# A streaming encoder: rows move in 14 transfers with a step between partitions, and the blocks of a tile take another order

### What does this kernel compute?

```python
h = jnp.einsum('bsd,de->bse', x, w_in)                     # 1024 -> 6 * 512
u, v, ga, bv, bg, gb = jnp.split(h, ...)
u = jax.nn.gelu(u, approximate=False)
v = layer_norm(jax.nn.gelu(v, approximate=False), a_ln_g, a_ln_b)
y_a = u * spatial_gating(v, a_ws, a_bias) * jax.nn.silu(ga)   # chunks of 128 positions, 8 heads
a = bv * jax.nn.sigmoid(bg)
c, new_hist = depthwise_causal_conv(conv_hist, a, b_conv_w, b_conv_b)   # width 31
y_b = jax.nn.silu(layer_norm(c, b_ln_g, b_ln_b)) * jax.nn.silu(gb)
y = jnp.einsum('bse,ed->bsd', jnp.concatenate([y_a, y_b], axis=-1), w_out)
x_new = layer_norm(ALPHA * x + y, post_ln_g, post_ln_b)
```

### What does the change do?

The channel order over partitions is changed on the host (w_in, w_out, taps and vectors permuted), so that the halves of a pair lie on every second partition. The shuffle takes eight transfers of 32 partitions into every fourth partition of Sb, and two that copy the even partitions of Sb, shifted by one column, to the odd ones; the unshuffle takes four. TensorE's order becomes bg, bv, v, u, ga, conv half, out half, conv half, out half, statistics, gb, sgu; the other engines follow it. The layer-1 sample unit moves from the end to the middle of its layer. The residual is loaded one unit later in the program, after the shuffle, and the norms of three of four output tiles go behind the normalisation of the convolution.

```diff
         self.T = sum(k for _, k in segs)
+
+
+def out_js(un, part):
+    return range(2 * part, min(2 * part + 2, un.nj))
 
 
 class Ring:
...
     for l in range(DEPTH):
         for t in range(n_tiles + 1):
-            if t == ((n_seq // 2) * tiles_per_seq if l == 0 else n_tiles):
+            if t == (n_seq // 2) * tiles_per_seq:
                 units.append(Unit(len(units), l, n_tiles, False, True, True, 1, NS, n_tiles * TT,
                                   [(DEC_SEQ * s, DEC_SEQ) for s in range(n_samp)], list(range(n_samp))))
             if t < n_tiles:
...
             for q in range(4):
-                for R in range(2):
-                    b0 = 16 * (4 * R + q)
-                    for o in range(2):
-                        src = a2T[b0:b0 + 16, o].rearrange("p m c -> p (m c)")
-                        for d in range(2):
-                            p0 = 64 * R + 32 * d + 16 * o
-                            dst = Sb[p0:p0 + 16, 4 * q:4 * q + 4, :].rearrange("p m c -> p (m c)")
-                            e.dma_start(out=dst[:, 0:1087], in_=src[:, d:d + 1087]).then_inc(s_sb[q // 2], 16)
+                for o in range(2):
+                    e.dma_start(out=Sb[2 * o::4, 4 * q:4 * q + 4, :].rearrange("p m c -> p (m c)"),
+                                in_=a2T[32 * q:32 * q + 32, o].rearrange("p m c -> p (m c)")).then_inc(s_sa[q // 2], 16)
+            for h in range(2):
+                e.wait_ge(s_sa[h], 64 * (n + 1))
+                e.dma_start(out=Sb[1::2, 8 * h:8 * h + 8, :].rearrange("p m c -> p (m c)")[:, 0:2175],
+                            in_=Sb[0::2, 8 * h:8 * h + 8, :].rearrange("p m c -> p (m c)")[:, 1:2176]).then_inc(s_sb[h], 16)
...
-                for j in range(4):
-                    for o in range(2):
-                        b0, p0 = 16 * (2 * j + rr), 32 * j + 16 * o
-                        e.dma_start(out=cU[b0:b0 + 16, 2 * o * T:2 * (o + 1) * T],
-                                    in_=cT[p0:p0 + 16, 2 * rr * T:2 * (rr + 1) * T]).then_inc(s_un, 16)
+                for o in range(2):
+                    e.dma_start(out=cU[rr::2, 2 * o * T:2 * (o + 1) * T],
+                                in_=cT[o::2, 2 * rr * T:2 * (rr + 1) * T]).then_inc(s_un, 16)
...
                 pe_in_block(e, un, "bg")
                 pe_in_block(e, un, "bv")
-                pe_in_block(e, un, "gb")
+                pe_v(e, un)
+                pe_in_block(e, un, "u")
                 if un.sample:
-                    pe_v(e, un)
-                    pe_in_block(e, un, "u")
                     pe_in_block(e, un, "ga")
+                    pe_in_block(e, un, "gb")
                     pe_out(e, units[n - 1], range(units[n - 1].nj))
                     pe_conv(e, un)
                     pe_sgu(e, un)
                     pe_stats(e, un)
                     continue
-                if n:
-                    if units[n - 1].sample:
-                        pe_out(e, units[n - 1], range(1))
-                        pe_v(e, un)
-                        pe_conv(e, un)
-                        pe_in_block(e, un, "u")
-                        pe_stats(e, un)
-                    else:
-                        for part in range(2):
-                            pe_out(e, units[n - 1], range(2 * part, 2 * part + 2))
-                            pe_conv(e, un, (part,))
-                        pe_v(e, un)
-                        pe_stats(e, un)
-                        pe_in_block(e, un, "u")
-                    pe_in_block(e, un, "ga")
-                else:
-                    pe_v(e, un)
-                    pe_in_block(e, un, "u")
-                    pe_conv(e, un)
-                    pe_in_block(e, un, "ga")
+                pe_in_block(e, un, "ga")
+                for part in range(2):
+                    pe_conv(e, un, (part,))
+                    if n:
+                        pe_out(e, units[n - 1], out_js(units[n - 1], part))
+                if n == 0:
                     pe_bias(e)
-                    pe_stats(e, un)
+                pe_stats(e, un)
+                pe_in_block(e, un, "gb")
                 pe_sgu(e, un)
             pe_out(e, units[-1], range(units[-1].nj))
...
         def act_unit(e, un):
             n = un.n
             act_bg(e, un)
-            act_gb(e, un)
+            act_v(e, un)
+            act_u(e, un)
+            act_vn(e, un)
             if un.sample:
-                act_cs(e, units[n - 1])
-                act_v(e, un)
-                act_u(e, un)
-                act_vn(e, un)
                 act_ga(e, un)
+                act_gb(e, un)
                 act_out(e, units[n - 1], range(units[n - 1].nj))
                 act_conv(e, un)
                 act_nav(e, un)
                 act_mean(e, un)
-                act_cs(e, un)
-                return
-            if n:
-                if units[n - 1].sample:
-                    act_out(e, units[n - 1], range(1))
-                    act_v(e, un)
-                    act_conv(e, un)
-                    act_u(e, un)
-                    act_vn(e, un)
-                    act_mean(e, un)
-                else:
-                    for part in range(2):
-                        act_out(e, units[n - 1], range(2 * part, 2 * part + 2))
-                        act_conv(e, un, (part,))
-                    act_v(e, un)
-                    act_mean(e, un)
-                    act_u(e, un)
-                    act_vn(e, un)
+            else:
                 act_ga(e, un)
-            else:
-                act_v(e, un)
-                act_u(e, un)
-                act_vn(e, un)
-                act_conv(e, un)
-                act_ga(e, un)
+                for part in range(2):
+                    act_conv(e, un, (part,))
+                    if n:
+                        act_out(e, units[n - 1], out_js(units[n - 1], part))
                 act_mean(e, un)
-            if n + 1 == NU or not units[n + 1].sample:
-                act_cs(e, un)
+                act_gb(e, un)
+            act_cs(e, un)
...
                 dve_bv(e, un)
+                dve_vbn(e, un)
+                dve_vshift(e, un)
                 if n:
-                    dve_yb(e, units[n - 1])
+                    dve_yb(e, prev)
...
+                elif prev.sample:
+                    dve_res(e, prev, 0)
+                    dve_csum(e, un)
+                else:
+                    dve_res(e, prev, 0)
+                    dve_res(e, prev, 1)
+                    dve_csum(e, un, (0,))
+                    dve_res(e, prev, 2)
+                    dve_csum(e, un, (1,))
+                    dve_res(e, prev, 3)
+                    dve_norm(e, prev, 0)
+                dve_rstd(e, un)
+                dve_cnorm(e, un, range(2))
                 dve_sgu(e, un)
+                dve_cnorm(e, un, range(2, 4))
+                if n and prev.sample:
+                    dve_norm(e, prev, 0)
+                elif n:
+                    for j in range(1, 4):
+                        dve_norm(e, prev, j)
...
             if n >= 2:
-                e.wait_ge(s_grp, pb.full((n - 2, "ga", 3)))
+                e.wait_ge(s_grp, pb.full((n - 2, "gb", 3)))
             src = xsT if un.sample else xpT[un.tile]
```

More of the change, by code:

```diff
@@ L123, in build_nc, with ring_out @@
     pb = Ring(NBANK)
-    def ring_out(p):
-        for i in range(2 * p.nj):
+    def ring_out(p, js):
+        for i in range(2 * js[0], 2 * js[-1] + 2):
             pb.add((p.n, "out", i), "D")
[L129 to L139, removed]
     for un in units:
         n = un.n
-        if un.sample:
-            ring_sample(un)
-            continue
         for m in range(4):
@@ L149, in build_nc @@
             pb.add((n, "bv", m), "D")
+        for j in range(un.nj):
+            pb.add((n, "v", j), "A")
         for m in range(4):
[L151 to L158, removed]
-            for m in range(4):
-                pb.add((n, "conv", CONV_ORDER[m]), "A")
-        if not v_first:
-            for part in range(2):
[L163 to L169, removed]
+            pb.add((n, "u", m), "A")
+        if un.sample:
+            for kind in ("ga", "gb"):
+                for m in range(4):
+                    pb.add((n, kind, m), "A")
+            ring_out(units[n - 1], range(units[n - 1].nj))
+            for r in CONV_ORDER:
+                pb.add((n, "conv", r), "A")
+            for m in range(4):
+                pb.add((n, "sgu", m), "D")
             pb.add((n, "mean", 0), "A")
             pb.add((n, "sq", 0), "D")
[L172 to L179, removed]
+            continue
         for m in range(4):
             pb.add((n, "ga", m), "A")
+        for part in range(2):
+            for r in CONV_ORDER[2 * part:2 * part + 2]:
+                pb.add((n, "conv", r), "A")
+            if n and out_js(units[n - 1], part):
+                ring_out(units[n - 1], out_js(units[n - 1], part))
         if n == 0:
@@ L184, in build_nc @@
                 pb.add(("bt", l), "D")
```

(166 more changed lines are left out.)

43 lines of the change are left out of this document (21 added, 22 removed).

### What does the profiler show before the change?

The page is one execution under the profiler, slowest core; times in us unless marked ns, Lnnn a source line. Parts: engine busy times, 40 slices in busy tenths (PEclk is TensorE's granted clock), DMA queues, the critical chain, the costliest instruction groups (busy, mean ns, idle before and its releaser), DMA issues.

```text
span 2326.1 us, 53119 instructions; the slowest of 8 cores (2297.3 to 2326.1 us)
## 1 busy us (share of the span) xinstructions
PE 2043.9 (88%) x18472; PEld 984.1 (42%) x18472; DVE 1323.6 (57%) x2370; ACT 1078.5 (46%) x2279; POOL 823.5 (35%) x1272
## 2 busy tenths in 40 slices
PE   6698999996879999998968999989899998989963
PEld 2344444443434444443434444444444444444431
DVE  2366655565546665554754556656555565655654
ACT  2355444454445544553444454554445455444542
POOL 1243343344324434443423333432333333233332
PEclk9799999998989999999989999999999999999976
DMA  9945654546545455456766444434344443434332
GB/s 161 174 124 130 145 115 117 130 117 143 112 98 133 122 141 144 106 127 147 163 145 150 117 109 122 123 98 123 95 113 105 119 118 105 123 93 115 99 94 67
DMA packets 183528, 283.86 MB, mean 122 GB/s; under 512 B 107680, under 2 KB 110496, under 8 KB 179424
## 3 DMA queue, kind: packets, MB, share of 16 engines
q1 hardware_dynamic: 165808, 229.31, 37.0%
q0 software_dynamic: 17456, 51.16, 13.5%
HBM read 140.40 MB, written 85.54 MB: 97 GB/s over the span
## 4 chain that ended last, share of the span: by engine, by line
SPq 34%; PE 29%; DVE 14%; issue 9%; DMA 8%; ACT 4%; POOL 1%; DVEq 0%; ACTq 0%; POOLq 0%
SPq L1075 16%; SPq L1086 13%; PE pb L363 10%; PE pb L465 9%; PE pb L375 5%; DMA cU<-cT 4%; SPq L1060 4%; PE pb L400 4%; ACT cT L520 2%; DMA Sb<-a2T 2%; DVE cT L831 2%; DVE st6v L813 2%; DVE cT L833 2%; DVE yT L706 2%; DVE xres L713 1%
## 5 line engine op out<-in xcount | busy, mean ns | idle before, releaser
L465 PE MATMUL pb<-w_o,yT 128*128 128x512 bf16 (+1 forms) x2080 | 484.3, 393 | 114.7 <-DVE yT L706 112.7
L465 PEld LDWEIGHTS pb<-w_o,yT 128*128 128x128 bf16 (+1 forms) x2080 | 206.2, 101 | 381.4 <-issue 162.3
L727 DVE SCALAR_TENSOR_TENSOR xres<-xres,pb 128x512 f32<-128x512 f32 (+1 forms) x260 | 175.8, 686 | 311.4 <-PE pb L465 311.3
L926 POOL TENSOR_TENSOR psc<-pst 128x2 f32<-128x2 f32 (+1 forms) x130 | 61.6, 474 | 764.2 <-ACT nt_a L531 764.2
L531 ACT ACTIVATE nt_a<-xres 128x512 bf16<-128x512 f32 (+1 forms) x260 | 164.3, 632 | 313.5 <-DVE xres L727 313.4
L553 ACT ACTIVATE sgb<-pb 128x512 f32<-128x512 f32 x128 | 76.5, 597 | 428.3 <-DVE yT L706 304.7
L961 POOL TENSOR_TENSOR tT<-tT,tmpa 128x512 f32<-128x512 f32 x128 | 167.3, 1335 | 273.8 <-ACT tmpa L617 273.8
L363 PE MATMUL pb<-xT,w_bg 128*128 128x512 bf16 (+1 forms) x1088 | 232.6, 373 | 25.3 <-DMA w_bg<-wb 18.8
L757 DVE SCALAR_TENSOR_TENSOR a2T<-tmpa,pb 128x512 bf16<-128x512 f32 x128 | 88.1, 690 | 288.0 <-PE pb L363 288.0
L375 PE MATMUL pb<-w_v,xT 128*128 128x512 bf16 (+1 forms) x1040 | 242.5, 393 | 0.0
L363 PE MATMUL pb<-xT,w_bv 128*128 128x512 bf16 (+1 forms) x1088 | 233.3, 373 | 10.4 <-DVE csq L841 8.5
(11 more groups left out here) (102 smaller groups left out, 2584.7 us busy)
## 6 DMA issues: line engine op xcount, KB each, us to landing
Sb<-a2T SPq DMA_DIRECT2D x1088, 34.0 KB, 2.0
xres<-xp SPq DMA_DIRECT2D x64, 512.0 KB, 7.0
cU<-cT SPq DMA_DIRECT2D x512, 64.0 KB, 2.5
x1f<-xres SPq DMA_DIRECT2D x64, 512.0 KB, 3.9
xres<-x1f SPq DMA_DIRECT2D x64, 512.0 KB, 5.9
yp<-xres SPq DMA_DIRECT2D x64, 512.0 KB, 3.5
x1b<-xres POOLq DMA_DIRECT2D x64, 256.0 KB, 5.4
xT<-xpT POOLq DMA_DIRECT2D x15, 1024.0 KB, 10.2
```

The lines of the kernel that those rows point to most:

```text
L465: ins = e.matmul(bank(key)[:un.pt, :], lhsT=yT[:, k, 128 * j:128 * j + un.pt], rhs=W["o0" if n2 == 0 else "o1"][:, k, :], start=(k == 0), ...
L727: e.scalar_tensor_tensor(out=xres[j][:PT, 512 * n2:512 * n2 + 512], in0=xres[j][:PT, 512 * n2:512 * n2 + 512], scalar=ALPHA, in1=bank(key) ...
```

### How fast was the old version?

| | before |
|---|---|
| time, median of 3 | 2336.49 us (2331.81 to 2382.62) |
| profiled execution: time / span | 2327.83 us / 2326.1 us |
| TensorE (PE) busy | 2043.9 us, 88% |
| VectorE / ScalarE / GpSimd busy | 1323.6 / 1078.5 / 823.5 us |
| granted TensorE clock, slowest core | 0.951 |
| chain that ended last | SPq 34%, PE 29%, DVE 14%, issue 9%, DMA 8% |
| hardware DMA queue | 165808 packets, 229.31 MB |

### Faster or slower?

New time over old: 0.9595, so faster.

The kernel after takes 2239.68 us (median of 4 runs, 2234.89 to 2241.94) against 2334.36 us before (median of 4 runs, one more than the table of before has): the ratio is 0.9595, with a 95% interval of 0.957 to 0.962. The forecast was 2190 us, between 2135 and 2285 us. The span of the profiled execution is 2233.3 us against 2326.1 us, 92.8 us less.

What follows compares the result with a forecast made beforehand. TensorE was taken to bound the kernel. Savings of about 60, 85 and some 20 us, against losses of 12 and 8 us, gave 145 us off 2336 us: 2190 us, between 2135 and 2285 us.

Steps and rivals of the forecast that it cites:

- TensorE bounds this kernel, with rounds of 61.5 us if nothing waits: Layer round between second output halves: 65.5 us, or 61.5 us without its 2.46 us wait and 1.56 us of slow running.
- The shuffle's 32 issues of 0.6 us do not fit into the 14 us that gb and an output half give: Convolution before the change: waits 65.2 us for shuffled rows, with 14 us to hide SyncE's 32 transfers of about 0.6 us.
- After the change the shuffle has v, u and ga, 21 us, to hide behind: Shuffle after the change: ten issues in two successive steps, with 21 us of TensorE work to hide behind.
- The unshuffle's issues lie on the chain to yT: Output product before: waits 112.7 us for yT; the chain, ending in 16 small unshuffle issues, has some 36 us to hide behind.
- Of 112.7 us of waits for yT about 60 go: Output product's waits: about 60 us saved; those round the two sample units and at the end stay.
- Of the 102 us of the convolution about 85 go: Convolution's waits: about 85 us saved, from 65.2 us for shuffled rows and 37.1 us put down to issue.
- Some 20 us of slow matmuls go: TensorE matmuls running slow after a wait, like the output half of 8.64 us against 7.08: some 20 us saved.
- 12 us more in the first unit: Start of the kernel: unit 0 waits longer for ga and gb weights, a loss of 12 us.
- The last tile and its tail cost 8 us: End of the kernel: the last tile's whole chain and four output tiles lie exposed, a loss of 8 us.
- The strongest counter-case: new waits of 4 to 5 us in every round from late residual loads: Late residual loads and norms add 4 to 5 us to 32 rounds; time near 2325 us; within 2% had 0.12.

### Why was the prediction right, and where it was not?

The main cause of the measured gain is the smaller number of DMA issues on SyncE's queue, 14 a unit instead of 48 for the same bytes, and not the new order. With the strided transfers alone, in the old order, the kernel took about 2137 us, 0.9185 of the time before; with the new order alone and the old transfers it took about 2424 us, 1.041 of it; with both it took 0.9595 of it. In microseconds of a run of 2329 us: the transfers win 190 and the order costs 95, with the old transfers and with the new ones alike. A round, below, lasts from one statistics product to the next, and round k ends with the k-th. The forecast of 2190 us had the sign, the range and the bound right, and it credited both parts with a gain. That the time came out inside the range owes something to luck: the transfers won more than the whole forecast gain of 145 us, and the order, which the forecast counted as a help, lost half of it again.

- *TensorE bounds the kernel, with rounds of 61.5 us if nothing waits.* Right: the rounds of layer 1 are 60.8 to 62.8 us after, and 61.3 us each, in rounds 3 to 8, with the transfers alone.
- *The shuffle's 32 issues of 0.6 us do not fit into the 14 us that gb and an output half give.* Right. Before, SyncE spends 21.9 us on them, with a transposed load of 4.2 us in front in layer 1; with ten issues of 6.9 us in all the same 14 us are enough, and the three waits of the output product and the convolution fell from 215 us to 60.6 us with the transfers alone. Moving the transposed load alone behind the shuffle, in the kernel before, took the time to 0.9823 of it. The Trainium skill's page "DMA: Bandwidth & Descriptors", in "Rules for kernel authors", says to coalesce many small transfers and that under 64 KB one pays mostly overhead; the traces agree, as 34 KB land in 2.0 us and 272 KB in 2.3 us. The same page, in "Issuing engines are not separate DMA queues", calls the issue time usually small relative to the transfer. Here the measurement decides otherwise: an issue of the shuffle or the unshuffle took 0.6 to 0.7 us beside 2.0 to 2.5 us from issue to landing, and 36.1 us of issues stood in a row in a round of 68 us.
- *After the change the shuffle has v, u and ga, 21 us, to hide behind.* Not so. VectorE's norms of the unit ahead stand before bv, and the shuffle cannot start until bv is emptied: in the kernel after it starts 7.5 us after bv's matmuls, and 13.4 us are left up to the end of ga. The new order gave it no more time than the old one, whose 14 us it uses nearly whole. With the old transfers in the new order the convolution waited 75.5 us for its rows, 65.2 us before.
- *The unshuffle's issues lie on the chain to yT.* Right outside the plain rounds of layer 1: with 16 transfers instead of 4, all else as with the transfers alone, the wait for yT rose from 39.8 to 86.3 us and the ratio to the kernel before from 0.9185 to 0.9452. That part is about 62 us of the 190. In the middle of layer 1 no wait for yT came back. The other 128 us are what is left for the shuffle and its place in the queue; no run put the shuffle's 32 issues back alone, so this share is a difference and not a measurement.
- *Of 112.7 us of waits for yT about 60 go.* Too small: 91 us went, as the sample units lost this wait too. They got others for it (v for its banks 12.2 us in all, the statistics of these units for their sums, up to 9.0 us at once).
- *Of the 102 us of the convolution about 85 go.* This is the term that failed. 42 us went (102.3 us before, 60.1 us after). The wait for Sb behaved, except for one of 15.5 us at the change of layers, where five weight loads of 1 MB are under way and the eight transfers of the shuffle take 14.6 us to land instead of 3.1 us. The waits put down to issue, 37.1 us, were taken as a part of the same wait and are 40.4 us after. They are stalls in the middle of a convolution half, when its data are there. With the transfers alone they fell to 15.4 us, so it is the new order that keeps them. It puts 2 MB of residual loads at the moment when the convolution begins: with these loads cut from 1024 columns to 16 in all units but the first two, the stalls fell to 17.9 us and the time by 1.4%, and in the rounds where loads were cut from 28.5 us to 5.8 us.
- *Some 20 us of slow matmuls go.* Open for the change itself, as its busy time lacks records. The output half behind a stall still takes 8.67 us against 6.85 us, and the granted clock of the slowest core is 0.956 (0.951 before). With the residual loads cut and all records there TensorE is busy for 2013.9 us, 30.0 us less than before. With the transfers alone the clocks of the cores are 0.977 to 0.981 and TensorE is busy for 2001.2 us with all records there, 42.7 us less than before.
- *12 us more in the first unit.* Of the right size: ga waits 16.4 us for its weights, 7.9 us before, and the first statistics come 5.6 us later, at 91.5 us, though gb's 7 us of work now stand behind them.
- *The last tile and its tail cost 8 us.* Too small. What follows the last tile's statistics, with the sample unit of layer 1 wherever it stands, is 101.6 us before and 116.6 us after (62.4 us at the end, and 54.2 us more than a plain round for the two rounds of the sample unit). With the sample unit back at the end of layer 1 the kernel took 0.9531 instead of 0.9595, some 15 us, with intervals that just overlap.
- *The strongest counter-case: new waits of 4 to 5 us in every round from late residual loads.* It came, by another way than named and in part. The residual was in time for VectorE in most rounds (5 waits for it in layer 0, 63.0 us in all). Its loads hurt by their traffic. Four rounds of layer 0 take 67.7 to 71.1 us instead of 61 us; with the loads cut, three of them fell to 60.8 to 63.5 us, and the fourth, in which the loads were not cut, stayed at 71.1 us. These rounds are why layer 0 gained next to nothing (rounds 3 to 8: 394.2 us before, 391.3 us after, 368.0 us with the transfers alone).

Where the order loses its time shows in the spans of two profiles that differ in the order alone, 2135.6 us with the transfers alone and 2233.3 us with the whole change: 18.5 us up to the second statistics (about 7 us of it only because the new order has done more work by then), 23.3 us in rounds 3 to 8, 17.5 us in the sample unit of layer 0 and the round behind it, 11.8 us in rounds 11 to 16, and 26.8 us from the end of the change of layers on. Not separated by a run: how much of the first and third belongs to which block of the order.

### What carries over to other kernels?

Add up the issues of a DMA queue between the event that frees the data and the instruction that wants them, before looking for more work to hide them behind: 48 issues of 0.6 to 0.7 us were almost half of a round here (31.9 us of 67.7 us), and merging them won twice what the whole change won. When a change has two parts, price each without the other; here the reordering, made to hide a wait, cost 95 us whether the wait was there or not. Before counting a block of work as time to hide behind, ask which engine has to free the data first, and what stands in its program ahead of that. And look at what a moved load collides with, not only at whether it lands in time.

### What did the runs show of the hardware that was not expected?

A step of two or four between partitions cost little or nothing. 256 KB on every second partition landed in 2.4 us and 64 KB with the same step in 2.0 us, where 64 KB on 16 adjacent ones took 2.5 us; 68 KB on every fourth landed in 2.1 us with the transfers alone (3.1 us in the whole change), where 34 KB on adjacent ones took 2.0 us. An issue of the shuffle or unshuffle took SyncE 0.6 to 0.8 us in either form.

TensorE can stop in the middle of a run of matmuls whose data are there. In the timelines here the convolution is the part with the most instructions a microsecond: 128 matmuls and as many weight loads in 1.9 us. The DMA engines in such a stop, in the kernel after, from 957.9 to 965 us:
```profile
q1 hardware_dynamic: 543, 1.97, 79.6%
q8 instruction: 1, 0.02, 0.8%
```

That data traffic sets off most of these stops is shown: they fell from 28.5 us to 5.8 us in the rounds in which the residual loads were cut, and a stop of 6.9 us stayed in a round in which the same run left these loads whole. By what path it does is not. Packets of instructions share the DMA engines with 1.97 MB of data in the stop above, and that TensorE waited for such a packet would fit the stops and their weight in the convolution; this is argued and no run here shows it.
